# The five output-projection tiles loaded in front of the second AdaLN part instead of between its last five tiles

**Profile.** One profiled execution on the slowest core, in us unless ns is written; L12 is line 12 of the kernel. 1 busy time (PEld: TensorE's weight loads), 2 busy tenths in 40 slices (PEclk: granted clock), 3 DMA queues, 4 the chain that ended last, 5 costly groups with the idle time before them and its releaser, 6 DMA issues.

```text
span 380.7 us, 7095 instructions; the slowest of 8 cores (374.5 to 380.7 us)
## 1 busy us (share of the span) xinstructions
PE 358.5 (94%) x2796; PEld 311.9 (82%) x2796; DVE 270.9 (71%) x540; ACT 182.6 (48%) x360; POOL 71.1 (19%) x68
## 2 busy tenths in 40 slices
PE   8877999999999998999999999989999999998972
PEld 7455767777887985999999999979999999896961
DVE  1679998995866999563679776356678767577464
ACT  2573545955992103657454343344554332344353
POOL 4410000646251009940045200000000000000000
PEclk9999999999999998899999999999999999999995
DMA  7997995016450160649979999999999999999401
GB/s 200 302 320 220 252 301 192 2 32 190 123 155 2 45 177 3 211 154 300 340 201 300 317 337 315 314 330 333 328 309 334 331 331 337 303 328 326 153 1 55
DMA packets 24851, 86.64 MB, mean 228 GB/s; under 512 B 2897, under 2 KB 4081, under 8 KB 24818
## 3 DMA queue, kind: packets, MB, share of 16 engines
q1 hardware_dynamic: 22658, 78.32, 64.7%
q10 hardware_dynamic: 2160, 7.87, 7.1%
HBM read 85.64 MB, written 0.54 MB: 226 GB/s over the span
## 4 chain that ended last, share of the span: by engine, by line
PE 64%; DVE 18%; DMA 9%; issue 3%; ACT 2%; SPq 2%; DVEq 0%; ACTq 0%
PE ps L1860 17%; PE ps L1673 7%; PE ps L1462 5%; PE ps L1466 5%; PE ps L1463 5%; DMA ring<-wbig_in 5%; DMA ada_early<-ada_in 4%; PE ps L1743 4%; DVE sub_tmp L1248 3%; DVE inv_lanes L1252 3%; DVE ada_early L1059 2%; PE ps L1541 2%; PE ps L1721 2%; DVE x_t L1113 2%; DVE h_lo L1075 2%
## 5 line engine op out<-in xcount | busy, mean ns | idle before, releaser
L1860 PEld LDWEIGHTS ps<-h,ring 128*128 128x128 f32 x704 | 82.0, 190 | 5.4 <-issue 1.6
L1860 PE MATMUL ps<-h,ring 128*128 128x130 f32 x704 | 83.7, 276 | 1.6 <-DVE h L1360 0.9
L1379 DVE TENSOR_TENSOR down_lo<-ring,down_hi 128x1024 fp32r<-128x1024 f32 x22 | 26.9, 1225 | 22.0 <-ACT down_hi L1023 22.0
L1673 PE MATMUL ps<-h_ext,rest_raw 128*128 128x130 f32 (+2 forms) x320 | 41.9, 282 | 0.0
L1673 PEld LDWEIGHTS ps<-h_ext,rest_raw 128*128 128x128 f32 x320 | 39.1, 195 | 0.4
L1059 DVE SCALAR_TENSOR_TENSOR ada_late<-ada_late,c_act 128x1024 f32<-128x1024 f32 x24 | 31.2, 1311 | 2.2 <-DMA ada_late<-ada_in 2.2
L1023 ACT ACTIVATE down_hi<-ring 128x1024 fp32r<-128x1024 f32 x22 | 23.1, 1052 | 14.3 <-DMA ring<-wbig_in 14.0
L1462 PE MATMUL ps<-h_hi,wv_hi 128*128 128x512 f32 x64 | 26.4, 413 | 0.0
L1466 PE MATMUL ps<-h_hi,wv_lo 128*128 128x512 f32 x64 | 25.7, 401 | 0.0
L1463 PE MATMUL ps<-h_lo,wv_hi 128*128 128x512 f32 x64 | 25.5, 398 | 0.0
L1462 PE MATMUL ps<-down_hi,act_hi 128*128 128x512 f32 x44 | 19.3, 438 | 2.5 <-ACT act_hi L1034 2.5
(11 more groups left out here) (294 smaller groups left out, 737.8 us busy)
## 6 DMA issues: line engine op xcount, KB each, us to landing
ring<-wbig_in SPq DMA_DIRECT2D x74, 512.0 KB, 18.1
ada_late<-ada_in SPq DMA_DIRECT2D x24, 512.0 KB, 7.9
ada_early<-ada_in SPq DMA_DIRECT2D x16, 512.0 KB, 6.3
rest_raw<-wrest_in ACTq DMA_DIRECT2D x15, 512.0 KB, 6.2
x_t<-x_in SPq DMA_DIRECT2D x8, 512.0 KB, 10.5
ada_gate<-ada_in SPq DMA_DIRECT2D x8, 512.0 KB, 18.8
rest_raw<-wrest_in SPq DMA_DIRECT2D x5, 512.0 KB, 7.2
wv_raw<-wv_in SPq DMA_DIRECT2D x4, 512.0 KB, 9.4
```

What stands on the lines that cost most here:

```text
L1379: dve.tensor_tensor(down_lo[f % 3][:, :], ring[big_index("down", f) % RING][:, :], down_hi[f % 3][:, :].bitcast(F32), ALU.subtract).then_i ...
L1673: mm = pe.matmul(bank(rest_bank(i))[:, lo:EXT], rest_raw[REST_SLOT[i]][:, k, :], h_ext[:, k, lo:EXT], start=(k == 0), stop=(k == KT - 1))
L1860: mm = pe.matmul(dst[:, 0:OUT], w[:, k, :], h2[:, k, :], start=(k == 0), stop=(k == KT - 1))
```

**Starting point.**

| what | value |
|---|---|
| time, median of 3 runs | 379.69 us (379.63 to 380.42) |
| time of the profiled execution | 382.47 us |
| its span, slowest core (core 3) | 380.7 us |
| PE, DVE, ACT busy, share of the span | 94%, 71%, 48% |
| DMA | 86.64 MB, mean 228 GB/s |
| first load of `ada_late` issued | 153.03 us |
| loads of `ring` 0 to 3 issued, each behind an `ada_late` load | 209.64, 211.68, 216.55, 218.96 us |
| sums of `ada_late` on VectorE | 166.2 to 233.9 us, 24 of about 1.2 us |
| steps of the delta rule | about 172 to 236 us |
| first product of the output projection | 231.9 us |
| MLP products from | 254.4 us |

**Task.**

```python
mod = (c_act @ ada_w[i] + ada_b[i])[:, None, :]
sh1, sc1, gt1, sh2, sc2, gt2 = jnp.split(mod, N_MOD, axis=-1)
h = rmsnorm(x, norm1_w[i]) * (1.0 + sc1) + sh1
p = h @ w_in[i]
...
o = gated_delta_rule(l2norm(q), l2norm(k), v, g, beta)   # 8 chunks of 128 in the kernel, each on the state before it
y = jnp.concatenate([ya, yb], axis=-1) @ w_out[i]
x = x + gt1 * y
h = rmsnorm(x, norm2_w[i]) * (1.0 + sc2) + sh2
gate, up = jnp.split(causal_dwconv(h @ w_up[i], conv_ff_w[i]), 2, axis=-1)
x = x + gt2 * ((jax.nn.silu(gate) * up) @ w_down[i])
return rmsnorm(x, norm_f_w)
```

**Patch.** SyncE issues the loads of `ring` tiles 0 to 4 in one go, ahead of `ada_late` tile 16, instead of one behind each of `ada_late` tiles 35 to 39. Buffers, waits, semaphores and all other engines' programs are the same.

```diff
-OUT_AT = ADA_GT2 - 5
...
             for i in range(ADA_DVE, ADA_GT2):
+                if i == ADA_DVE:
+                    for m in range(5):
+                        load_big(m)
                 load_ada(i)
-                if i >= OUT_AT:
-                    load_big(i - OUT_AT)
             for i in range(5, NBIG):
```

**Forecast.** The prediction took TensorE to bound the kernel from 150 to 240 us and summed 379.7 + 0.9 (later AdaLN tiles) + 0.3 (first four sums) = 380.9 us, with a range of 379.2 to 383.0 us.

**Effect.** New time over old: 1.0277, so slower.

The change made the kernel slower: 390.44 us (median of 4 runs, 389.52 to 391.71) against 379.68 us (379.63 to 380.42), a ratio of 1.0277 with a 95% interval of 1.0249 to 1.0304. The profiled execution took 390.30 us, and its slowest core (core 4) has a span of 388.6 us. The profiled execution of the kernel before was itself 2.8 us above that kernel's median, so between the two traces only 7.9 us of the loss are seen (380.7 to 388.6 us).

The account below looks back on a forecast made before the run.

Parts of the forecast that it names:

- TensorE bounds this part: From 150 to 240 us TensorE is busy for nearly every microsecond, and the chain of waits runs over it.
- the way is slower: Whole kernel: predicted 380.9 us after 379.7 us, with a chance of 0.52 for slower by over 0.2%.
- the five tiles are worth 8.2 us of DMA: The moved 2.62 MB, at the 150 to 170 us rate of 3.21 MB in 10.0 us busy, take 8.2 us.
- some 5 idle microseconds take a part: Before 170 us, some 5 of 10 idle DMA microseconds can take the loads; about 3.3 us is pushed beyond.
- the first four sums cost 0.3 us: Ahead of the first step, the first four AdaLN sums end later, perhaps beyond the slack: 0.3 us.
- later tiles land about 3 us late, for 0.9 us: Later AdaLN tiles land about 3 us later, the next step's addition starts about 1 us later; 0.9 us carried on.
- nothing is gained behind 234 us: Ring tiles 9 to 19 are still released at about 234 us, so the MLP's stream starts no earlier.
- the four buffers recover further on: Behind the first steps the four buffers recover; no term of its own was put for it.

**Why the prediction was wrong.**

The forecast was 380.9 us, 1.2 us above the kernel before; measured were 390.44 us, 10.8 us above it. The main cause: the first four late AdaLN tiles landed behind the five output-projection tiles and beside five tiles of ScalarE's queue. VectorE's four sums stood waiting for them in front of the delta rule's first step, TensorE ran dry, and its granted clock fell to half behind that. On the slowest core of the profile VectorE waited 12.1 us for these tiles, TensorE then 9.45 us for VectorE, and the fourth tile was there at 180.4 us; before, the fourth sum started at 169.8 us without a wait. With the five tiles left in front but the four sums taken out of the first step's way, the second step began at 180.5 us on the mean of the cores, as in the kernel before (181.6 us), instead of 189.9 us. With the five tiles issued right behind the four AdaLN tiles, the first step's values came at 171.3 and 170.9 us in two profiles, instead of 177.2 us (172.0 us before).

- **That TensorE bounds this part, and that the way is slower:** right. The path runs over TensorE, and what it lost between the delta rule's first steps is still there at the MLP's first product: 8.3 us (254.3 to 262.7 us, mean of cores). Of that 2.0 us are regained in the MLP, and the mean of the eight spans grows by 6.1 us. The slowest core's span grows by 7.9 us, as the cores' MLP starts lie further apart: 259.6 to 267.5 us instead of 252.4 to 255.6 us.
- **That the five tiles are worth 8.2 us of DMA and some 5 idle microseconds take a part:** right. Between 160 and 170 us the engines moved 308 GB/s instead of 187, and their busy share rose from 0.53 to 1.01, which is 4.8 us.
- **That the first four sums cost 0.3 us, and later tiles land about 3 us late, for 0.9 us:** this is the step that failed, and the term of 0.3 us above all; no reason was given for its size. The prediction took the surplus that was left at 170 us (8.2 less some 5, put at 3.3 us) as the lateness of every tile. But a tile is late by all that goes ahead of it. The first four had all of the 8.2 us put in front of them, and the later they moved, the more of ScalarE's five tiles, issued from 158 to 171 us, shared the engines with them (this second part is read from the times of issue and landing, not tried). On the slowest core the fourth sum began 10.6 us later than on the slowest core before, and on the mean of the cores 7.8 us later. After VectorE's slack of 2.5 us (mean) the first step's values came 5.3 us later, where 0.3 us had been put. The 0.9 us for later tiles didn't come as a wait at all on the slowest core: its fifth and sixth sums waited for no tile, and the second step's addition waited 8.42 us for TensorE.
- **What a wait costs:** the prediction counted idle time only. The granted clock fell from 1.00 to 0.50 after TensorE had been idle for most of 5 us, and the stretch from the first step's values to the second step's addition grew from 9.6 to 12.7 us on the mean of the cores. In the kernel before it was 8.3 us on five cores, whose clock stayed at 1.00, 12.7 us on two, whose clock fell, and 10.0 us on one, whose clock fell for a shorter time; in the change the clock fell on all eight, and it was 12.0 to 13.2 us. With TensorE kept busy in the wait by 28 products without use, the MLP began 2.6 us earlier (260.1 us). Together: 5.3 us of wait and 3.0 us of longer stretch, most or all of it clock, are the 8.3 us. The Trainium skill, "TensorE: Matmul & The Clock Gate", "Part 1: The HAM clock gate", says that the clock is halved unless recent activity keeps it up; the trace agrees: on core 3 of the change TensorE was busy for 1.77 us of the 5 us ahead of the stretch at 0.50.
- **That nothing is gained behind 234 us, because the queue had just run dry:** wrong, though small. The windows of core 3 before and core 4 after, at the same place in the work:

```profile
231.00:234.00 3.00, 3.00 (x29) 3.00 (x28) 2.50 (x6) 2.65 (x5) 0.20 (x1) 1.00 1.02 337
234.00:237.00 3.00, 3.00 (x28) 2.92 (x27) 1.96 (x9) 0.91 (x1) 0.00 (x0) 1.00 0.82 284
```

```profile
244.00:247.00 3.00, 3.00 (x29) 3.00 (x28) 2.50 (x6) 2.61 (x5) 0.21 (x1) 1.00 0.00 0
247.00:250.00 3.00, 3.00 (x28) 2.92 (x28) 2.00 (x9) 0.95 (x1) 0.00 (x0) 1.00 0.25 41
```

  Before, the engines were full up to 234 us, and at 0.82 behind it, when the last step's product released the next ring tiles, so the queue had not run dry ahead of it; after, they had stood idle for 3 us. The next tiles so had no backlog ahead of them, and the MLP took 112.8 us instead of 114.8 us on the mean of the cores. That this gain comes from the backlog is argued from the windows, not isolated.
- **That the four buffers recover further on:** right. From the second step's addition to the MLP's first product it is 72.8 us in both kernels.

What stays open: why the cores differ so much in the change (first step's values from 174.6 to 181.6 us). One core issued its ring loads 2.7 us earlier than another (150.3 and 153.0 us) and had its fourth AdaLN tile 6.5 us earlier; that the five tiles of the other queue make the rest is likely, but it wasn't tried. Open too is what the 1.9 to 3.0 us are made of by which the MLP still began late with the five tiles right behind the first four needed ones: VectorE waited 3.2 to 10.0 us for the fifth tile there, but the granted clock fell as well, on some cores before that wait could stop TensorE.

**What to carry to other kernels.**

Before moving loads forward, find the first consumer behind the place where they go, and count everything that shares the engines until its tile lands, loads of other queues too; idle time of the DMA engines in a window says nothing on who is served first. Here two tiles in front were free (a ratio of 0.998) and five cost 2.8%, on different chips. Where a late tile stops TensorE, add the price of the halved clock after it to that of the wait. And if a stream has slack further down, put the extra loads behind the tiles that the next step needs: in the same place, but behind the four, they cost 0.8% instead of 2.8%. No placing that was tried is shown to be faster than the kernel before.

**What the runs showed of the hardware.**

- A load of 512 KB took 22.33 us to land with full engines, behind eight others of its own queue, while another queue's five tiles, issued up to 13 us later, were served beside it and took 9.2 to 9.9 us each; the median of `ada_late` before was 7.9 us.
- A gap in which TensorE was busy for 1.77 us of 5 us was followed by at least 10 us (175 to 185 us) at 0.50 of the clock, though TensorE was busy again for 4.17 us of the first 5 us of them. In the kernel before, cores 4 and 6 had such a fall too, behind a stretch with 3.48 us busy of 5 us, though no tile was late there; the stretch from the first step's values to the second step's addition took 12.7 us on them, and 8.3 us on the five cores that stayed at 1.00. Core 4 of the kernel before:

```profile
170.00:175.00 5.00, 3.48 (x117) 3.25 (x114) 3.98 (x6) 3.81 (x6) 1.05 (x1) 1.00 1.03 358
175.00:180.00 5.00, 5.00 (x69) 4.94 (x66) 0.00 (x0) 1.68 (x3) 0.00 (x0) 0.54 0.87 285
```
